# A squared-ReLU MLP in exact-float passes: two interleaved block loops, or two phases with seven block products

## The chip, the cores and the metric

One core of one Trainium2 chip. The metric is the device time of one execution in microseconds (us); lower is better.

## What is computed

A two-layer decoder step: 1024 prompt tokens and 32 sample tokens (8 sequences of 4), width 1024. Each layer ends in the part that changes:

```
def sq_relu_mlp(xn, w1, w2):            # w1: 1024 x 4096, w2: 4096 x 1024
    return jnp.square(jax.nn.relu(xn @ w1)) @ w2
xp = xp + rmsnorm(sq_relu_mlp(rmsnorm(xp, g[4]), w_ff1[l], w_ff2[l]), g[5])
xs = xs + rmsnorm(sq_relu_mlp(rmsnorm(xs, g[4]), w_ff1[l], w_ff2[l]), g[5])
```

## The kernel before

The kernel is a row of stages; a stage is a block of five instruction streams (TensorE, ScalarE, VectorE, SyncE for the DMAs, GpSimd) that wait for each other on semaphores, each stream in the order in which it is written. The residual `G.x` (8 tiles of 128 prompt tokens and one of 32 sample tokens, 1024 wide) stays in SBUF. All of float32's precision is kept by splitting each operand into a high part (rounded, by ScalarE) and a low part (the rest, by VectorE), and by three matmuls for each product (`times3`, L177 to L181: high by low, low by high, high by high).

`stage_mlp` (L383) runs once for each layer. Its tokens stand in three groups: 384, 384 and 256+32. A group has 32 steps, one for 128 hidden columns each, 96 steps in all:

- `up(s)` (L465): 8 x 3 matmuls of the group's width (384 or 288 columns) give 128 hidden columns in one PSUM bank. `rectify` (L552, ScalarE) and `square` (L673, VectorE) make the hidden activations, `round_hidden` (L560) and `low_hidden` (L684) split them.
- `down(s)` (L478): for each token tile and each half of the output 3 matmuls of 512 columns add into 6 PSUM banks (18 matmuls; 12 in the third group, whose 32 sample tokens go by `down_sample`, L491, once in two steps, in plain float32 from the unsplit w2 tiles).
- TensorE's order is `up(s+1)`, `down(s)`; w1 and w2 come in chunks of two steps (1 MB each). w2 has three chunk buffers, six steps deep (L440), and every group reads both weights again.
- Between groups `tail` (L570 and L690) normalizes the group's tiles and adds them to `G.x`, and TensorE waits for `y_free` (L484).
- Ahead of the first step the tokens of the first group are scaled, transposed (L461), multiplied by the gain (L660) and split (L550, L668); the other groups' are done between the steps.

Round w2 comes two steps ahead: in step s ScalarE runs `round_w2(s + 2)` (L531, L536), VectorE `low_w2(s + 2)` (L647, L650).

`stage_out` (L184) is the projection with residual that stands ahead of the MLP; its SyncE stream loads weights and waits for little else.

Of the kernel before, what the change touches and what calls it, by code (L numbers as in the profile page):

```python
# [19 lines left out]
P = 128  # L20
# [9 lines left out]
H = 8  # L30
# [153 lines left out]
def stage_out(nc, G, name, src, K, weight, gain, scratch=None, rows=False, state=None):  # L184
# [3 lines left out]
    with Stage(nc, name) as S:  # L188
# [21 lines left out]
        @block.sync  # L210
        def _(sp):
            for k in range(kt):
                if k >= 4:
                    sp.wait_ge(w_low, k - 3)
                    sp.wait_ge(sampled, k // 2 - 1)
                sp.dma_start(raw[:, k % 4], weight[k * P:(k + 1) * P, :]).then_inc(w_in[k % 4], 16)
            if state is not None:
                sp.dma_start(G.o["c_s"][0].rearrange("b h v e -> v b h e"),
                             state.rearrange("p (b h e) -> p b h e", b=DB, h=H)).then_inc(state_stored, 16)
                sp.wait_ge(state_stored, 16)  # L220
            sp.dma_start(g, bc(gain.rearrange("(o n) -> o n", o=1), [P, D])).then_inc(gain_in, 16)
            sp.wait_ge(gain_in, 16)

# [159 lines left out]
def stage_mlp(nc, G, name, gain_in, w1, w2, gain):  # L383

    NF = DFF // P
    FC = 2
    RING = 3
    groups = [(3 * i, ROWS[3 * i:3 * i + 3]) for i in range(3)]
    steps = [(g, j) for g in range(3) for j in range(NF)]
    S_ALL = len(steps)  # L390
    halves = [(t, hf) for t in range(NT + 1) for hf in range(2)]
    turn_at = {NF * g + 10 + 3 * q: 6 * (g + 1) + q for g in range(2) for q in range(6)}
    with Stage(nc, name) as S:
        xh, xl = (S.sb(n, [P, 2, KD, 3 * P], F32R) for n in ("xh", "xl"))
        w1b = S.sb("w1b", [P, 2, KD, FC * P])
        w2b = S.sb("w2b", [P, 3, FC, D])
        w1h, w1l = (S.sb(n, [P, RING, KD, P], F32R) for n in ("w1h", "w1l"))
        w2h, w2l = (S.sb(n, [P, RING, D], F32R) for n in ("w2h", "w2l"))
        hh, hl = (S.sb(n, [P, 2, 3 * P], F32R) for n in ("hh", "hl"))
        hf_ = S.sb("hf", [P, 2, 3 * P])  # L400
        relu = S.sb("relu", [P, 2, 3 * P])
        gB = S.sb("g", [P, D])
        y = S.sb("y", [P, 2, D])
        junk = S.sb("junk", [P, D])
        gT = S.sb("gT", [P, KD])
        rs = S.sb("rs", [P, NT + 1])
        scaled = y
        full = S.sb("full", [P, 2, 4, P])
        st = G.st
        stat = G.stat[:, 0:NT + 1]  # L410
        gain_row_in, gain_col_in = S.sem("gain_row_in"), S.sem("gain_col_in")
        w1_in = [S.sem(f"w1_in{i}") for i in range(2)]
        w2_in = [S.sem(f"w2_in{i}") for i in range(3)]
        high1, low1, high2, low2, hidden, rectified, sq_done, rounded, activated, used, sample_used = (
            S.sem(s) for s in ("high1", "low1", "high2", "low2", "hidden", "rectified", "sq_done", "rounded", "activated",
                               "used", "sample_used"))
        meaned, rooted_in, inverted, row_scaled, turned, gained, x_high, x_low = (
            S.sem(s) for s in ("meaned", "rooted_in", "inverted", "row_scaled", "turned", "gained", "x_high", "x_low"))
        squared, rooted, inv, y_free, added, x_squared, s_moved, s_summed, cleared = (
            S.sem(s) for s in ("squared", "rooted", "inv", "y_free", "added", "x_squared", "s_moved", "s_summed", "cleared"))  # L420
# [4 lines left out]
        def width(g):  # L425
            return sum(groups[g][1])

        @block.sync
        def _(sp):
            sp.dma_start(gT[:], gain_in.rearrange("(k p) -> p k", p=P), allow_slow_non_contiguous=True).then_inc(gain_col_in, 16)  # L430
            for c in range(S_ALL // FC):
                cc = c % (NF // FC)
                if c >= 2:
                    sp.wait_ge(low1, FC * (c - 1))
                sp.dma_start(w1b[:, c % 2], w1v[:, :, cc * FC * P:(cc + 1) * FC * P]).then_inc(w1_in[c % 2], 16)
                if c >= 3:
                    sp.wait_ge(low2, FC * (c - 2))
                if c - 3 >= 2 * NF // FC:
                    sp.wait_ge(sample_used, c - 2 - 2 * NF // FC)
                sp.dma_start(w2b[:, c % 3], w2v[:, cc * FC:(cc + 1) * FC, :]).then_inc(w2_in[c % 3], 16)  # L440
                if c == 1:
                    sp.dma_start(gB[:], bc(gain.rearrange("(o n) -> o n", o=1), [P, D])).then_inc(gain_row_in, 16)
            sp.wait_ge(gain_row_in, 16)

        @block.tensor
        def _(pe):
            bank_uses = []

            def bank():
                n = len(bank_uses)  # L450
                if n >= 2:
                    pe.wait_ge(*bank_uses[n - 2])
                return 6 + n % 2

            def turn(e, b):
                t, hf = halves[e]
                r = ROWS[t]
                pe.wait_ge(row_scaled, t + 1)
                for k in range(4):
                    kk = 4 * hf + k  # L460
                    ins = nc.tensor.transpose(G.ps[:, b, k * P:k * P + r], scaled[0:r, t % 2, kk * P:(kk + 1) * P],  # L461
                                              G.ident[0:r, 0:r])
                ins.then_inc(turned, 1)

            def up(s):  # L465
                g, j = steps[s]
                w = width(g)
                pe.wait_ge(low1, s + 1)
                if j == 0:
                    pe.wait_ge(x_low, 6 * (g + 1))  # L470
                b = bank()
                bank_uses.append((rectified, s + 1))
                for k in range(KD):
                    ins = times3(nc, G.ps[:, b, 0:w], w1h[:, s % RING, k, :], w1l[:, s % RING, k, :],
                                 xh[:, g % 2, k, 0:w], xl[:, g % 2, k, 0:w], k == 0, k == KD - 1)
                ins.then_inc(hidden, 1)

            def down(s):  # L478
                g, j = steps[s]
                pe.wait_ge(low2, s + 1)  # L480
                pe.wait_ge(activated, s + 1)
                for i in range(3 if g < 2 else 2):
                    if g and j == 0:
                        pe.wait_ge(y_free, 3 * (g - 1) + i + 1)  # L484
                    for n in range(2):
                        tok, half = slice(i * P, (i + 1) * P), slice(n * 512, (n + 1) * 512)
                        ins = times3(nc, G.ps[:, 2 * i + n, :], hh[:, s % 2, tok], hl[:, s % 2, tok],
                                     w2h[:, s % RING, half], w2l[:, s % RING, half], j == 0, j == NF - 1)
                ins.then_inc(used, 1)

            def down_sample(s):  # L491
                if s == 2 * NF + 1:
                    pe.wait_ge(y_free, 6)
                c = s // FC
                for q in range(2):
                    for n in range(2):
                        o = 64 * q + 32 * n
                        ins = nc.tensor.matmul(G.ps[o:o + NS, 4, :], hf_[:, (s - 1 + q) % 2, 2 * P:2 * P + NS],  # L498
                                               w2b[:, c % 3, q, n * 512:(n + 1) * 512], start=(s == 2 * NF + 1),
                                               stop=(s == S_ALL - 1), tile_position=(0, o))  # L500
                ins.then_inc(sample_used, 1)

            keep_warm(nc, G, 7, 9)
            for e in range(6):
                turn(e, e)
            keep_warm(nc, G, 7, 4)
            up(0)
            for s in range(S_ALL):
                if s + 1 < S_ALL:
                    up(s + 1)  # L510
                if s in turn_at:
                    e = turn_at[s]
                    b = bank()
                    bank_uses.append((gained, e + 1))
                    turn(e, b)
# [3 lines left out]
            if name == "mlp0":  # L519
                keep_warm(nc, G, bank(), 16)  # L520

        @block.scalar
        def _(act):
            def round_w1(s):
                c = s // FC
                act.wait_ge(w1_in[c % 2], 16 * (c // 2 + 1))
                if s >= RING:
                    act.wait_ge(hidden, s - RING + 1)
                nc.scalar.copy(w1h[:, s % RING], w1b[:, c % 2, :, (s % FC) * P:(s % FC + 1) * P]).then_inc(high1, 1)  # L529

            def round_w2(s):  # L531
                c = s // FC
                act.wait_ge(w2_in[c % 3], 16 * (c // 3 + 1))
                if s >= RING:
                    act.wait_ge(used, s - RING + 1)
                nc.scalar.copy(w2h[:, s % RING], w2b[:, c % 3, s % FC, :]).then_inc(high2, 1)  # L536

            def scale(t):
                r = ROWS[t]
                if t >= 2:  # L540
                    act.wait_ge(turned, 2 * (t - 1))
                nc.scalar.activation(scaled[0:r, t % 2, :], G.x[0:r, t, :], ACT.Copy, scale=stat[0:r, t:t + 1]).then_inc(row_scaled, 1)  # L542

            def round_x(e):
                t, hf = halves[e]
                r, g, i = ROWS[t], t // 3, t % 3
# [3069 lines left out]
```

## Time and profile before

| | us |
|---|---|
| median of 3 runs (lowest, highest) | 3617.06 (3616.76, 3617.72) |
| span of the profiled execution | 3618.8 |
| first MLP stage | 1200.7 to 1994.0 |
| second MLP stage | 2811.6 to 3605.9 |
| TensorE matmul busy | 3306.3 (91%) |
| VectorE busy, ScalarE busy | 1765.0 (49%), 1492.6 (41%) |
| data moved | 341.94 MB, mean 94 GB/s |

Of the profiled execution the span, from the first to the last instruction, is the time at hand; it is 1.7 us above the median of the three runs. "Busy" of TensorE counts overlapping matmuls by their length in the pipeline, so what a matmul costs is read from the distance of two starts. A stage's time is from its first SyncE instruction to the first of the next stage.

### The profile page before, as it was taken

How to read it: one execution, taken by the hardware profiler on the slowest of the kernel's cores; microseconds unless marked ns; L12 is line 12 of the kernel's file. 1: busy time of each engine (PE TensorE's matmuls, PEld its weight loads, DVE VectorE, ACT ScalarE, POOL GpSimd, SP SyncE). 2: the span in 40 equal slices, each digit the busy share in tenths (PEclk: the TensorE clock that was granted, in tenths of full speed). 3: DMA queues.
4: the chain of work that ended last, by engine and by line, in shares of the span. 5: the costliest groups of instructions: out<-in, count | busy, mean ns of one | idle time of the engine just before them, and what ended most of it. 6: DMA issues, size and time to landing. Idle time of an engine off the chain costs nothing. (4 is left out here: it accounts for less than half of the span.)

```text
span 3618.8 us, 44774 instructions
## 1 busy us (share of the span) xinstructions
PE 3306.3 (91%) x17479; PEld 2593.1 (72%) x17479; DVE 1765.0 (49%) x3075; ACT 1492.6 (41%) x2581; POOL 156.1 (4%) x168
## 2 busy tenths in 40 slices
PE   8869988876988999999999999998988999999996
PEld 6724643444786799899887677675786799899785
DVE  5576996623335444444444431066335444444443
ACT  6454553622344433433443431154334433433443
POOL 0021110033000000000000000012000000000000
PEclk9989998997989999999999999998999999999998
DMA  3123104056031433333352210012120433333353
GB/s 105 24 61 84 47 23 131 1 192 239 1 119 39 133 130 117 122 134 117 128 163 82 65 35 25 23 25 81 33 96 30 157 128 117 123 133 117 128 163 106
DMA packets 226199, 341.94 MB, mean 94 GB/s; under 512 B 34376, under 2 KB 163120, under 8 KB 225989
## 3 DMA queue, kind: packets, MB, share of 16 engines
q1 hardware_dynamic: 214212, 297.13, 25.4%
q0 software_dynamic: 11776, 41.95, 3.5%
q8 instruction: 140, 2.29, 0.3%
q14 instruction: 71, 0.57, 0.1%
HBM read 328.56 MB, written 10.19 MB: 94 GB/s over the span
## 5 line engine op out<-in xcount | busy, mean ns | idle before, releaser
L650 DVE TENSOR_TENSOR s_mlp_w2l<-s_mlp_w2b,s_mlp_w2h 128x1024 fp32r<-128x1024 f32 x192 | 235.2, 1226 | 582.3 <-ACT s_mlp_w2h L536 582.3
L179 PE MATMUL ps<-s_mlp_xl,s_mlp_w1h 128*128 128x384 f32 (+1 forms) x1536 | 497.3, 324 | 1.9 <-DVE s_mlp_xl L668 1.9
L181 PE MATMUL ps<-s_mlp_xh,s_mlp_w1h 128*128 128x384 f32 (+1 forms) x1536 | 494.3, 322 | 0.0
L180 PE MATMUL ps<-s_mlp_xh,s_mlp_w1l 128*128 128x384 f32 (+1 forms) x1536 | 493.6, 321 | 0.0
L536 ACT CAST s_mlp_w2h<-s_mlp_w2b 128x1024 fp32r<-128x1024 f32 x192 | 201.5, 1050 | 586.5 <-PE ps L181 586.4
L179 PE MATMUL ps<-s_mlp_w2l,s_mlp_hh 128*128 128x512 f32 x1024 | 404.5, 395 | 20.5 <-DVE s_mlp_hl L687 16.2
L181 PE MATMUL ps<-s_mlp_w2h,s_mlp_hh 128*128 128x512 f32 x1024 | 402.1, 393 | 0.0
L180 PE MATMUL ps<-s_mlp_w2h,s_mlp_hl 128*128 128x512 f32 x1024 | 402.1, 393 | 0.0
L179 PEld LDWEIGHTS ps<-s_mlp_xl,s_mlp_w1h 128*128 128x128 f32 x1536 | 288.3, 188 | 34.6 <-issue 28.4
L180 PEld LDWEIGHTS ps<-s_mlp_xh,s_mlp_w1l 128*128 128x128 f32 x1536 | 288.3, 188 | 6.2
L181 PEld LDWEIGHTS ps<-s_mlp_xh,s_mlp_w1h 128*128 128x128 f32 x1536 | 288.2, 188 | 0.0
L644 DVE TENSOR_TENSOR s_mlp_w1l<-s_mlp_w1b,s_mlp_w1h 128x1024 fp32r<-128x1024 f32 x192 | 234.4, 1221 | 31.7 <-ACT s_mlp_w1h L529 31.7
L179 PEld LDWEIGHTS ps<-s_mlp_w2l,s_mlp_hh 128*128 128x128 f32 x1024 | 193.2, 189 | 60.2 <-DVE s_mlp_w2l L650 17.2
L181 PEld LDWEIGHTS ps<-s_mlp_w2h,s_mlp_hh 128*128 128x128 f32 x1024 | 193.0, 188 | 41.8
L180 PEld LDWEIGHTS ps<-s_mlp_w2h,s_mlp_hl 128*128 128x128 f32 x1024 | 193.2, 189 | 35.3
L529 ACT CAST s_mlp_w1h<-s_mlp_w1b 128x1024 fp32r<-128x1024 f32 x192 | 200.5, 1044 | 13.7 <-DMA s_mlp_w1b<-w_ff 13.7
L682 DVE TENSOR_TENSOR s_mlp_hf<-s_mlp_relu 128x384 f32<-128x384 f32 (+1 forms) x192 | 100.6, 524 | 185.6 <-PE ps L498 100.8
L558 ACT ACTIVATE s_mlp_relu<-ps 128x384 f32<-128x384 f32 (+1 forms) x192 | 89.0, 464 | 226.0 <-PE ps L181 226.0
L1351 PE MATMUL ps<-xnT,s_convsel_w 128*128 128x352 f32 x576 | 178.9, 466 | 1.3 <-DMA s_convsel_w<-w_in_even 1.3
L1351 PEld LDWEIGHTS ps<-xnT,s_convsel_w 128*128 128x128 f32 x576 | 108.1, 192 | 56.9 <-DMA s_convsel_w<-w_in_even 1.3
L1436 ACT ACTIVATE s_convsel_marks<-s_convsel_marks 128x1024 f32<-128x1024 f32 (+2 forms) x96 | 90.1, 940 | 75.6 <-DVE s_convsel_marks L1537 75.6
L2881 PE MATMUL ps<-xnT,s_qkg_w 128*128 128x352 f32 x384 | 120.0, 474 | 0.0
(564 smaller groups left out, 5815.6 us busy)
## 6 DMA issues: line engine op xcount, KB each, us to landing
s_mlp_w1b<-w_ff SPq DMA_DIRECT2D x96, 1024.0 KB, 6.0
s_mlp_w2b<-w_ff SPq DMA_DIRECT2D x96, 1024.0 KB, 8.1
x_kb<-cache_mem_k SPq DMA_DIRECT2D x16, 512.0 KB, 6.7
x_vb<-cache_mem_v SPq DMA_DIRECT2D x2, 4096.0 KB, 21.3
s_orows_raw<-w_in_odd SPq DMA_DIRECT2D x32, 256.0 KB, 3.1
s_convsel_w<-w_in_even SPq DMA_DIRECT2D x12, 512.0 KB, 3.9
x<-x_prompt SPq DMA_DIRECT2D x8, 512.0 KB, 5.7
ev_mixT<-w_in_even SPq DMA_DIRECT2D x16, 256.0 KB, 4.2
```

Of the source, the lines that this page charges most:

```text
L179: nc.tensor.matmul(out, ah, bl, start=first, stop=False, skip_group_check=True)
L180: nc.tensor.matmul(out, al, bh, start=False, stop=False, skip_group_check=True)
L181: return nc.tensor.matmul(out, ah, bh, start=False, stop=last, skip_group_check=True)
L529: nc.scalar.copy(w1h[:, s % RING], w1b[:, c % 2, :, (s % FC) * P:(s % FC + 1) * P]).then_inc(high1, 1)
L536: nc.scalar.copy(w2h[:, s % RING], w2b[:, c % 3, s % FC, :]).then_inc(high2, 1)
L558: nc.scalar.activation(relu[:, s % 2, 0:w], G.ps[:, b, 0:w], ACT.Relu).then_inc(rectified, 1)
L644: nc.vector.tensor_tensor(w1l[:, s % RING], w1b[:, c % 2, :, (s % FC) * P:(s % FC + 1) * P], w1h.bitcast(F32)[:, s % RING], ALU.subtract). ...
L650: nc.vector.tensor_tensor(w2l[:, s % RING], w2b[:, c % 3, s % FC, :], w2h.bitcast(F32)[:, s % RING], ALU.subtract).then_inc(low2, 1)
L682: nc.vector.tensor_tensor(hf_[:, s % 2, 0:w], v, v, ALU.mult).then_inc(sq_done, 1)
L1351: ins = nc.tensor.matmul(G.ps[:, i % 6, 0:CW], w[:, q % 4, k, :], G.xnT[:, k, c * CW:(c + 1) * CW], start=(k == 0), stop=(k == KD - 1))
L1436: nc.scalar.activation(v, v, ACT.Copy, accum_out=cnt[:, s:s + 1]).then_inc(summed, 1)
L2881: ins = nc.tensor.matmul(G.ps[:, i % 6, 0:CW], w[:, n // 2 % 2, k, (n % 2) * P:(n % 2 + 1) * P], G.xnT[:, k, c * CW:(c + 1) * CW], start=( ...
```

## The change

The MLP becomes two phases.

Phase one, all 1024 prompt tokens by all 4096 hidden columns, in 16 pairs of 256 hidden columns: tokens, hidden columns and the 1024 inputs are each halved, and a pair's 2x2x2 block product is made of 7 block products instead of 8 (sums and differences of blocks of w1 and of x first, combinations of the results after). A product is 4 x 3 matmuls of 512 columns. The sample tokens go in plain float32, in 8 narrow matmuls for each pair (`sample_up`) and 2 small ones (`fold`). ScalarE does relu and square as two operations, in place. The activations (512 columns by 128, 256 KB) are stored to HBM, 4 stores for each pair.

Phase two is `down` alone, with activations and w2 loaded step by step from HBM (tiles in groups of 3, 3 and 2). Each step loads w2 (512 KB) and the activations (192 or 128 KB) into four buffers each. All of x is scaled in place and serves as workspace in phase one, so `stage_out` stores it to HBM first, and it is loaded again in phase two.

```
 stage_out, SyncE:
+            if spilled is not None:
+                for t in range(NT):
+                    sp.wait_ge(added, t + 2)
+                    sp.dma_start(G.xd[:, t, :], G.x[:, t, :]).then_inc(spilled, 16)
 stage_mlp, SyncE:
+            def load_w2(s):
+                f = s % NF
+                if s < 4:
+                    sp.wait_ge(product, N - 6)
+                else:
+                    sp.wait_ge(low2, s - 3)
+                if s - 4 >= 2 * NF:
+                    sp.wait_ge(sample_used, (s - 4 - 2 * NF) // 2 + 1)
+                sp.dma_start(w2b[:, s % 4], w2v[:, f, :]).then_inc(w2_in[s % 4], 16)
+            def load_h(s):
...
+                    sp.wait_ge(low_h, s - 3)
...
+                sp.dma_start(hraw[:, s % 4, 0:n * P], G.hd[f, :, t0 * P:(t0 + n) * P]).then_inc(h_in[s % 4], 16)
...
+            for j in range(CR):
+                sp.wait_ge(stored[j], 16 * len(range(j, 4 * PAIRS, CR)))
+            sp.wait_ge(s_squared, PAIRS)
+            sp.dma_start(gB[:], bc(gain.rearrange("(o n) -> o n", o=1), [P, D])).then_inc(gain_row_in, 16)
+            for s in range(4, S_ALL):
+                load_w2(s)
+                load_h(s)
+                if s % 2 == 0 and s < 20:
+                    t = s // 2 - 2
+                    sp.dma_start(G.x[:, t, :], G.xd[:, t, :]).then_inc(x_in[t], 16)
 TensorE:
+            def multiply(n):
+                p, i = divmod(n, 7)
...
+                pe.wait_ge(w_low, n + 1)
...
+                if i == 2:
+                    pe.wait_ge(u1_kept, p + 1)
+                if i == 6:
+                    pe.wait_ge(combined, 5 * p + 3)
                 for k in range(4):
+                    if n == 0 and k:
+                        warm(8)
+                    if p == 0:
+                        pe.wait_ge(x_low, 7 * k + low_at[i] + 1)
+                    ins = times3(nc, G.ps[:, b, :], slot(n, 0)[:, k], slot(n, 1)[:, k], XB[:, i, 0, k], XB[:, i, 1, k],
+                                 k == 0 and i not in (2, 6), k == 3)
             def down_sample(s):
...
+                        ins = nc.tensor.matmul(G.ps[o:o + NS, 2, :], hs[:, s % NF - 1 + q, :], w2b[:, (s - 1 + q) % 4, n * 512:(n + 1) * 512],
...
                 ins.then_inc(sample_used, 1)
...
             for s in range(S_ALL):
-                if s + 1 < S_ALL:
-                    up(s + 1)
...
                 down(s)
                 if s >= 2 * NF and s % 2:
                     down_sample(s)
 ScalarE, phase one (iteration n):
+                if n + LEAD < N:
+                    round_w(n + LEAD)
+                if i == 1:
+                    act.wait_ge(product, n)
...
+                    nc.scalar.copy(u1, G.ps[:, bank(p, 0), :]).then_inc(u1_kept, 1)
...
+                nc.scalar.activation(c, c, ACT.Relu).then_inc(relued, 1)
+                act.wait_ge(relued, q + 1)
+                nc.scalar.activation(c, c, ACT.Square).then_inc(activated, 1)
 ScalarE, phase two:
             for s in range(S_ALL):
                 if s + 2 < S_ALL:
                     round_w2(s + 2)
+                if s + 1 < S_ALL:
+                    round_h(s + 1)
+                if s in tail_at:
+                    tail(tail_at[s])
+                if s - 1 in tail_at:
+                    square_x(tail_at[s - 1])
 VectorE, ahead of phase one:
+            for k in range(4):
+                low_x(k, 0)
+                dve.wait_ge(gained, 4 * k + 4)
+                sum_x(k, 0, 1, 0)
+                sum_x(k, 1, 3, 1)
...
+                for j in range(3, 7):
+                    low_x(k, j)
...
+            sum_w(1)
+            sum_w(2)
+            sum_w(4)
+            low_w(2)
 VectorE, phase two:
             for s in range(S_ALL):
                 if s + 2 < S_ALL:
                     low_w2(s + 2)
+                if s + 1 < S_ALL:
+                    rest_of_h(s + 1)
+                if s in tail_at:
...
+                    tail(tail_at[s])
```

`LEAD` is 6 products, `N` 112, `NF` 32; `round_h` and `rest_of_h` split a step's loaded activations, and `used_before(s - 1)` (of `round_w2(s)`: `s - 2`) holds them until TensorE has done with the buffer. Ahead of phase one ScalarE scales 5 tiles and VectorE 4, TensorE transposes all prompt tokens in 16 lots, ScalarE multiplies the 16 by the gain and rounds 28 blocks (7 operands by 4 k), and VectorE makes 16 sums and 28 low parts, each 128x512.

## Rows read from the trace of the kernel before

**Rows 1.** The page: span and TensorE's share.
```profile
span 3618.8 us, 44774 instructions
PE 3306.3 (91%) x17479; PEld 2593.1 (72%) x17479; DVE 1765.0 (49%) x3075; ACT 1492.6 (41%) x2581; POOL 156.1 (4%) x168
```
**Rows 2.** Groups by line: busy us, mean ns of one, idle before and releaser.
```profile
L179 PE MATMUL ps<-s_mlp_xl,s_mlp_w1h 128*128 128x384 f32 (+1 forms) x1536 | 497.3, 324 | 1.9 <-DVE s_mlp_xl L668 1.9
L179 PE MATMUL ps<-s_mlp_w2l,s_mlp_hh 128*128 128x512 f32 x1024 | 404.5, 395 | 20.5 <-DVE s_mlp_hl L687 16.2 <-DVE s_mlp_y L702 4.3
L650 DVE TENSOR_TENSOR s_mlp_w2l<-s_mlp_w2b,s_mlp_w2h 128x1024 fp32r<-128x1024 f32 x192 | 235.2, 1226 | 582.3 <-ACT s_mlp_w2h L536 582.3
L536 ACT CAST s_mlp_w2h<-s_mlp_w2b 128x1024 fp32r<-128x1024 f32 x192 | 201.5, 1050 | 586.5 <-PE ps L181 586.4
```
**Rows 3.** Windows: length, busy of PE, PEld, DVE, ACT, POOL; clock, DMA share, GB/s.
```profile
2811.50:2832.00 20.50, 17.40 (x52) 9.43 (x53) 10.80 (x17) 10.13 (x14) 0.00 (x0) 0.83 0.75 242
2832.00:3104.00 272.00, 272.00 (x1391) 248.14 (x1390) 120.55 (x145) 101.67 (x141) 0.00 (x0) 1.00 0.40 131
3393.00:3590.00 197.00, 196.93 (x1192) 163.73 (x1195) 89.97 (x116) 78.68 (x115) 0.00 (x0) 0.99 0.44 139
```
**Rows 4.** Timeline of TensorE in the first group: start us, length, line.
```profile
3016.21 0.39 PE L179 MATMUL ps<-s_mlp_w2l,s_mlp_hh 128*128 128x512 f32 x1
...
3020.33 0.33 PE L179 MATMUL ps<-s_mlp_xl,s_mlp_w1h 128*128 128x384 f32 x1
...
3024.17 0.33 PE L180 MATMUL ps<-s_mlp_xh,s_mlp_w1l 128*128 128x384 f32 x1
```
**Rows 5.** Timeline, a stage's ends: SyncE, the first product, the last tails.
```profile
2811.57 0.38 SPq L430 DMA_DIRECT2D s_mlp_gT<-norm_g  x1
...
2831.59 0.47 PE L179 MATMUL ps<-s_mlp_xl,s_mlp_w1h 128*128 128x384 f32 x1
...
3589.82 1.02 ACT L583 ACTIVATE s_mlp_junk<-ps 128x1024 f32<-128x1024 f32 x1 [4.10 <-PE ps L181]
...
3605.88 0.38 SPq L3521 DMA_DIRECT2D out_y_prompt<-x  x1
```
**Rows 6.** Lines by form: operations 512 wide on ScalarE and VectorE.
```profile
L550 ACT CAST s_mlp_xh<-s_mlp_full 128x512 fp32r<-128x512 f32 x32 | 19.8, 620 | 44.9 <-DVE s_mlp_full L660 44.9
L668 DVE TENSOR_TENSOR s_mlp_xl<-s_mlp_full,s_mlp_xh 128x512 fp32r<-128x512 f32 x32 | 22.1, 689 | 14.1 <-ACT s_mlp_xh L550 13.7
```
**Rows 7.** The chain of waits, third group: start us, length, what.
```profile
3397.39 1.00 PE ps L498 x8
...
3410.39 1.00 PE ps L498 x8
```
**Rows 8.** Timeline of SyncE just after the second of these.
```profile
3411.50 0.37 SPq L440 DMA_DIRECT2D s_mlp_w2b<-w_ff  x1
```
**Rows 9.** DMA issues of 512 KB: count, KB, median us to landing.
```profile
s_xq_w<-w_xq SPq DMA_DIRECT2D x8, 512.0 KB, 4.0
...
xnT<-w_xo SPq DMA_DIRECT2D x8, 512.0 KB, 4.6
```
**Rows 10.** Windows of 1 us, columns as in Rows 3: two idle stretches of TensorE.
```profile
1778.00:1779.00 1.00, 0.00 (x0) 0.00 (x0) 1.00 (x2) 1.00 (x2) 0.00 (x0) 0.70 0.00 0
...
1785.00:1786.00 1.00, 1.00 (x4) 0.51 (x3) 0.00 (x0) 0.00 (x0) 0.00 (x0) 0.89 0.00 0
...
3120.00:3121.00 1.00, 0.00 (x0) 0.03 (x1) 1.00 (x3) 1.00 (x2) 0.00 (x0) 1.00 0.80 139
```
**Rows 11.** Timeline of TensorE where the two stretches end.
```profile
1781.24 0.77 PE L179 MATMUL ps<-s_mlp_w2l,s_mlp_hh 128*128 128x512 f32 x1 [5.78 <-DVE s_mlp_hl L687]
...
1782.23 0.63 PE L181 MATMUL ps<-s_mlp_w2h,s_mlp_hh 128*128 128x512 f32 x1
...
1784.79 0.60 PE L181 MATMUL ps<-s_mlp_w2h,s_mlp_hh 128*128 128x512 f32 x1
...
3121.00 0.47 PE L179 MATMUL ps<-s_mlp_w2l,s_mlp_hh 128*128 128x512 f32 x1 [2.30 <-DVE s_mlp_hl L687]
```

More of the change, by code:

```diff
@@ L385, in stage_mlp @@
     NF = DFF // P
[L386 to L389, printed above, removed]
+    PAIRS = NF // 2
+    N = 7 * PAIRS
+    LEAD = 6
+    SLOTS = 8
+    CR = 6
+    B11, B21, T2, T1, T3, B22, T4 = range(7)
+    low_at = {B11: 0, B21: 1, B22: 2, T1: 3, T3: 4, T2: 5, T4: 6}
+    quarter_of = {B11: 0, T1: 0, T3: 1, B21: 2, T4: 2, B22: 3, T2: 3}
+    order_x = (B11, B21, B22, T1, T3, T2, T4)
+    groups = [(0, 3), (3, 3), (6, 2)]
@@ new lines, in stage_mlp @@
+        sums = space[:, 0:2048].rearrange("p (s n) -> p s n", s=4)
+        u1, u2, u4 = (space[:, 2048 + 512 * j:2560 + 512 * j] for j in range(3))
+        cr = space[:, 3584:3584 + 512 * CR].rearrange("p (s n) -> p s n", s=CR)
+        part = space[:, 6656:6912]
+        stmp = space[:, 6912:6976].rearrange("p (f t) -> p f t", f=2)
+        stack = space[:, 6976:6976 + NS]
+        full = [raw[:, 1].rearrange("p k n -> p (k n)").rearrange("p (q n) -> p q n", q=4),
+                H_.rearrange("p (q n) -> p q n", q=4)]
@@ L409, in stage_mlp @@
+        s_scaled = H_[0:NS, 0:D]
+        hs = H_[:, 0:D].rearrange("p (f t) -> p f t", f=NF)
+        xs = H_[:, D:D + KD * NS].rearrange("p (k t) -> p k t", k=KD)
         st = G.st
         stat = G.stat[:, 0:NT + 1]
[L411 to L416, printed above, removed]
@@ L465, in up, with warm @@
[L465 to L476, printed above, removed]
+            def warm(n):
+                for _ in range(n):
+                    nc.tensor.matmul(G.ps[:, 0, 0:256].rearrange("p (a t) -> p a t", a=2), G.ident[:],
+                                     bc(G.ident[:].unsqueeze(1), [P, 2, P]), start=True, stop=True)
@@ new lines, in sample_up @@
+            def sample_up(p):
+                if p == 0:
+                    pe.wait_ge(xs_made, 1)
+                else:
+                    pe.wait_ge(s_rectified, p)
+                pe.wait_ge(w1_in[p % 2], 16 * (p // 2 + 1))
+                for k in range(KD):
+                    o = 32 * (k % 4)
+                    ins = nc.tensor.matmul(G.ps[o:o + NS, 7, 0:2 * P], xs[:, k, :], raw[:, p % 2, k, :], start=(k < 4), stop=(k >= 4),
+                                           tile_position=(0, o))
+                ins.then_inc(sampled, 1)
@@ L478, in down @@
             def down(s):
-                g, j = steps[s]
+                g, f = steps[s]
+                t0, nt = groups[g]
                 pe.wait_ge(low2, s + 1)
[L481 to L484, printed above, removed]
+                pe.wait_ge(low_h, s + 1)
+                for i in range(nt):
+                    t = t0 + i
+                    b = tile_bank(t)
+                    if f == 0:
+                        if t == 0:
+                            pe.wait_ge(combined, 5 * PAIRS - 5)
+                        elif t == 1:
+                            pe.wait_ge(u2_kept, PAIRS)
+                            pe.wait_ge(combined, 5 * PAIRS - 4)
+                        elif t == 2:
+                            pe.wait_ge(combined, 5 * PAIRS - 3)
+                            pe.wait_ge(s_rectified, PAIRS)
+                        elif t == 3:
+                            pe.wait_ge(combined, 5 * PAIRS)
+                        else:
+                            pe.wait_ge(y_free, t - 3)
@@ L519, in _, with used_before @@
             if name == "mlp0":
-                keep_warm(nc, G, bank(), 16)
+                pe.wait_ge(y_free, 6)
+                keep_warm(nc, G, 4, 16)
+        def used_before(eng, s):
+            g, f = divmod(s, NF)
+            if f == 0:
+                eng.wait_ge(tile_done, 3 * g)
+            else:
+                eng.wait_ge(used, (NF - 1) * g + f)
         @block.scalar
         def _(act):
[L524 to L529, printed above, removed]
@@ L570, in tail, with round_h @@
+            def round_h(s):
+                n = groups[steps[s][0]][1] * P
+                if s >= 2:
+                    used_before(act, s - 1)
+                act.wait_ge(h_in[s % 4], 16 * (s // 4 + 1))
+                nc.scalar.copy(hh[:, s % 2, 0:n], hraw[:, s % 4, 0:n]).then_inc(high_h, 1)
             def tail(t):
```

536 lines of the change are left out of this document (331 added, 205 removed).

## The prediction

> **What bounds the kernel now.** I read the page first: TensorE is busy for 91% of the span [rows 1]. The groups by line say with what: the two products of the MLP's loops, while VectorE and ScalarE spend most of their time ahead of the w2 split waiting for it [rows 2]. The windows show it stage by stage: in the second MLP's first group TensorE is busy all of 272 us, VectorE 121 and ScalarE 102, the clock is at full speed, and the DMA engines are 40% busy [rows 3]. So a step costs what its matmuls cost. The distance of two starts is that cost: 18 matmuls of 512 columns take from 3016.21 to 3020.33, 0.229 us each, and 22 of 384 take 3.84 us, 0.1745 each [rows 4]. A stage lasts 3605.88 - 2811.57 = 794 us, of which 20.0 go by before the first product and 16.1 after the last one [rows 5]; the first MLP stage is within 1 us of it. Fewer columns mean less time only if each product still finds its operands.
>
> **The sum for one MLP after the change**, from the stage's start.
>
> *Ahead of the products.* Three small operations on the statistics (0.75 us, an estimate), ScalarE's five scalings (1.1 us each, 1024 wide as those of [rows 2]), a transpose (0.5), four gains and a rounding at 0.6 [rows 6] lead to the first high part at about 9.8. Then VectorE is the longer of the two: 28 low parts and 16 sums, 44 operations, 512 wide. They last 0.69 us [rows 6] and, run back to back, start about 0.61 apart (half of the 1.23 of one twice as wide, [rows 2]); I take 0.64, 28.2 us. ScalarE's 44 operations at 0.62 [rows 6] lie beside them. Two low parts of w1 stand between (1.2 us): the last low part of x is done at 39.2. Product 2 then still needs the sample's x, three sums and its own low part (3.1 us), so it starts at 42.3. Products 0 and 1 lie before it, which makes the head worth 42.3 - 2 x 2.74 = 36.8 us. TensorE stands still for some 4 us just before, so I add 2.5 for a start at the low clock (bounds 0 and 3.6; rows 11 have 4 us at the low clock, which lose 1.9): **39**. The spill of x adds nothing: its last 512 KB go out at the last residual add, ahead of one more squaring (1.0 us, like that of [rows 5]), and land 4.0 to 4.6 us later [rows 9], at 3.6 at the latest, while the sample's scaling ends at 1.9: 0 to 1.7 us, and I take 0, since the stage's start has costs of its own. The scaling moves into place from a buffer, at the same price.
>
> *Phase one.* 112 products x 12 matmuls x 0.2286 = **307** us. Before, the same work was 64 x 24 matmuls of 384 columns (268 us) and 32 x 24 of 288 columns (104 us: a pair of steps is 13.0 us [rows 7], less 24 x 0.2286 and 1.0). The sample's part is 8 + 2 small float32 matmuls for each pair. The nearest row is `down_sample`: 4 matmuls of 512 columns in 1.0 us [rows 7], as many columns in all as the 8 of 256. With 0.4 for the fold, 16 x 1.4 = **22**. The other engines have the time: for a pair of 19.2 + 1.4 us VectorE has 4 sums, 7 low parts, 5 combinations, 16 x 0.69 = 11 us, and ScalarE 7 roundings, 2 copies, 4 relus and 4 squares, 17 x 0.62 = 10.5 us, with one small copy. The relu and the square in place are 8 of those and cost nothing while this cover holds; without it they would be 5 us a pair. The waits inside a pair leave a product's time: u1 is copied within 0.7 us of product 0's end and is asked for 2.74 us later, and the combination ahead of product 6 likewise. The stores and the w1 load are 2 MB in 20 us, about 100 GB/s, below the 131 of the first group now [rows 3]. Each buffer comes back over a pair later.
>
> *Between the phases.* The first w2 tiles can only load in the last pair, and VectorE's combination for the last product stands behind their split: 2 us. After the last product a combination, relu and square stand ahead of the next splits: 0.7. SyncE waits for the last stores, then issues the gain row and only then the loads of step 4: 2 us. Together **5**.
>
> *Phase two, groups 1 and 2.* 64 x 18 x 0.2286 = 263, and 2 for a bank that waits for its tail: **265**. In a step of 4.1 us ScalarE needs 1.05 + 0.48 and VectorE 1.23 + 0.52 (the roundings of w2 by rows 2, of 384 columns by width), in sequence 3.0. That is hidden, with 1.1 to spare.
>
> *Phase two, group 3.* Here is the term that decides. A step has 12 matmuls, 2.74 us, and a pair of steps has `down_sample`, 1.0. w2 has four step buffers instead of three chunks of two, and from step 68 on a load waits for the `down_sample` that reads the buffer: that of step 68 for the one of step 65. But ScalarE rounds w2 two steps ahead and *before* the activations of the next step: at step 66 it stands at `round_w2(68)`, whose data have only just been asked for, and `round_h(67)` is queued behind it; VectorE stands in the same order. Counted from the end of `down_sample(65)`:
> - SyncE issues at 0.1, as now: the sample's matmuls end at 3411.39 and the load stands at 3411.50 [rows 7, 8];
> - 512 KB land 4.0 to 4.6 us later in the medians, some of them queued behind others [rows 9]; alone I take 3.8;
> - w2 high 1.05, w2 low 1.23 [rows 2], activations low 0.4, steps of signalling 0.1: 6.7.
>
> TensorE has done step 66 at 2.74 and stands idle until 6.7. Then come 2.74 and 1.0: a pair takes 10.5 us where its matmuls take 6.5. `round_w2(69)` and `round_h(68)` are in time, so step 68 starts at once, and step 69 waits again. This repeats for the loads of steps 68, 70, ..., 94: 14 pairs.
>
> The clock comes on top. The trace shows an idle stretch of 5.8 us in which the granted clock fell from 2.4 to 1.2 GHz after about 3 us (1.00, then 0.70) and came back only at 1785.2, so that matmuls ran at (1784.79 - 1782.23) / 6 = 0.43 apart for 4 us; a stretch of 2.3 us kept the clock [rows 10, 11]. The new one, 4 us, lies between. Bounds are 0 and 12 x 0.2 = 2.4 us for each pair. I take 0.9, a fall in rather more than half of them that costs some 1.5. The Trainium skill, "TensorE: Matmul & The Clock Gate", section "HAM oscillation — how this bites in real kernels", tells of a loop that waits for a transfer between bursts of matmuls and starts each burst at the low clock. By that the upper bound would hold in each pair.
>
> 14 x 11.4 + 2 x 6.5 + 1.3 for the tails = **174**, where the third group now takes 197 with its `up` [rows 3].
>
> *End.* Tile 6 is done 1.4 us before tile 7 and its tail starts then: 16.1 - 1.4, **15**.
>
> 39 + 307 + 22 + 5 + 265 + 174 + 15 = 827, against 794: **33 us more for each MLP**, 66 for both. On the profiled execution's 3618.8 us that is 3685; its span is 1.7 above the median of the runs, so 3683. What the seven products gain (372 us of `up` become 329, and 11 us go of the 19 that transposes and waits between groups take now: 794 - 36 - 372 - 351 for `down` - 16 for the sample) is given back by a head that is 19 us longer and by 69 us of waits in the third group.
>
> **Rivals.**
> - *The clock falls in no pair.* For it: 2.3 us left it alone, and 4 us isn't 5.8. Against: it fell about 3 us into the long stretch. A pair takes 10.5, and 2 x 14 x 0.9 = 25 us go: 3658. This is my own theory's lower half.
> - *It falls in every pair*, the skill's case above, at the full 2.4: 2 x 14 x 1.5 = 42 us more, 3725.
> - *The third group does not wait* (the other side). If w2 arrives early enough, a pair takes 6.5 and a stage 827 - 14 x 4.9 = 758: 3618.8 - 72 = 3547 in the span, 3545 in the median. For it: the DMA engines are mostly free, and now the same chain costs nothing with buffers six steps deep. Against: the order of the waits forbids it, whatever the DMA's speed. It decides where a pair falls below 9.0 us, since 14 x 2.4 = 34 is the loss; then landing would have to take 2.3 us with no loss of clock, and no row has 512 KB in that.
> - *Seven products don't run at 0.229*, or wait on their operands in phase one. By the rows of the first group, where each matmul also has its own weights, they do; 0.3 us of stall a product would be 34 us for each MLP, 3750. Everything in it has a product's slack, so I hold it unlikely.
>
> **How the numbers follow.** Forecast (a wait in each of 14 pairs, with the clock lost in some): 0.55. No fall: 0.2. Every pair: 0.12. No wait: 0.07. Stalls in phase one: 0.06. The forecast's own range is 3665 to 3705, from the landing (3.6 to 4.6, -6 to +22 us over 28 pairs) and 8 us for the heads. The range takes in the first rival, with its landing at the short end, and most of the second: 3635 to 3722. About 0.2%, 7 us, is what a measurement of this kernel can tell from no change. Slower by more: the first three cases, the stalls and a little less for errors in the smaller terms, 0.89. Within it: 0.03, since the third rival would have to be half right. Faster: 0.08, no wait, or a head and phase one shorter than I sum them.
>
> **What would show it.** In each MLP: the first product of full pace some 37 to 42 us after the stage's first instruction; products 2.74 us apart; steps of the first two groups of phase two 4.1 apart; and in the third, every second step, an idle TensorE of about 4 us ended by the low activations, with ScalarE's rounding of w2 released by its DMA in front of it, and pairs 10.5 to 12.9 us apart. The granted clock there should flicker between 1.00 and 0.5. Pairs of 6.5 us would make the forecast wrong at its root; products further apart than 2.8 us, or VectorE idle in the head, would make single terms wrong.

## The result, and the profile after

The changed kernel takes 3725.98 us, the median of 4 runs (3724.76 to 3727.61); the kernel before takes 3616.91 (4 runs, 3609.61 to 3617.72). The ratio is 1.0304, its interval 1.0289 to 1.0318: 109 us slower. The forecast was 3683, 66 us slower, with a range of 3635 to 3722. The sign, the place and the mechanism came out as forecast, the size did not. The profiled execution took 3724.76, and its span is 1.9 less.

The page, the span and TensorE's share, against [rows 1]:
```profile
span 3722.9 us, 43234 instructions
PE 3294.4 (88%) x16243; PEld 2425.6 (65%) x16243; DVE 1789.0 (48%) x3261; ACT 1575.4 (42%) x2849; POOL 154.6 (4%) x168
```
TensorE issues 1236 instructions fewer and yet is busy only 12 us less. Part of that is the low clock: the same 16243 instructions are busy for 3246.0 us, 48 less, in the run **order** below, whose third group keeps the full clock. The page's costliest groups show what it waits for, against [rows 2]:
```profile
L179 PE MATMUL ps<-s_mlp_w2l,s_mlp_hh 128*128 128x512 f32 x1024 | 425.3, 415 | 110.1 <-DVE s_mlp_hl L886 105.8
...
L713 ACT CAST s_mlp_w2h<-s_mlp_w2b 128x1024 fp32r<-128x1024 f32 x192 | 201.4, 1049 | 592.3 <-PE ps L181 298.4
...
L179 PE MATMUL ps<-s_mlp_XB,s_mlp_W 128*128 128x512 f32 x896 | 364.9, 407 | 16.2 <-DVE s_mlp_W L858 12.1
```
The first row stood at 404.5 us busy and 16.2 waiting for the low activations; now it is 425.3 and 105.8. The same operation of `down`, with the same columns, has gone from 395 to 415 ns. The products of phase one (third row) hardly wait: 16.2 us over both MLPs.

The second MLP by windows, cut at product 2, at the first `down`, after two groups, and at the last matmul; columns as in [rows 3]:
```profile
2860.55:2905.34 44.79, 30.88 (x144) 25.86 (x145) 37.16 (x62) 35.51 (x60) 0.00 (x0) 0.85 0.18 53
2905.34:3243.26 337.92, 336.22 (x1641) 261.59 (x1641) 158.53 (x264) 164.47 (x296) 0.00 (x0) 0.99 0.31 101
3243.26:3512.50 269.24, 266.42 (x1165) 219.34 (x1163) 120.40 (x142) 105.87 (x155) 0.00 (x0) 0.99 0.61 191
3512.50:3696.40 183.90, 132.28 (x501) 85.50 (x500) 51.90 (x69) 46.31 (x73) 0.00 (x0) 0.84 0.32 100
3696.40:3710.27 13.87, 0.01 (x2) 0.00 (x0) 8.49 (x10) 7.03 (x15) 0.00 (x0) 0.66 0.00 1
```
The lengths sum to 849.7; the stage took 794.3 before [rows 5]. The forecast's terms, cut at the same places, are 42.3 up to product 2, 328 up to the first `down` (110 x 2.74, the sample's 22, 2.5 for the low clock at the start and 2 for the first w2), 267.7, 174 and 15. So the misses are +2.5, +9.9, +1.5, +9.9 and -1.1, together 22.7 us in this MLP. Between the head and the end, only the fourth window has TensorE idle for long, 52 us of 184, at a mean granted clock of 0.84. The first MLP looks alike: 44.8 us up to product 2, and in its third group pairs of 12.5 us on average against 12.3.

One pair of steps in that window, in the chain of waits (start us, length, what):
```profile
3529.24 3.63 DMA s_mlp_w2b<-w_ff
3532.95 1.05 ACT s_mlp_w2h L713
3534.03 1.23 DVE s_mlp_w2l L881
3535.26 0.35 DVE s_mlp_hl L886
3535.60 0.14 issue
3535.74 0.47 PE ps L179
...
3540.01 1.32 PE ps L622 x8
3541.39 3.68 DMA s_mlp_w2b<-w_ff
```
This is the loop of the prediction, link by link: the load of step s stands behind the sample's matmuls, ScalarE's rounding behind the load, VectorE's low part behind that, the low activations behind that, TensorE last. From issue to the first matmul it takes 6.50 us (forecast 6.7). But from there to the next issue it takes 3541.39 - 3535.74 = 5.65, where 12 matmuls and the sample's four (eight records in the chain) want 3.8 at the full clock. The pair is 12.15, and 1.9 of it is the clock. The timeline of TensorE shows where two bursts start, the first 12.06 us before the second (idle before and its releaser in brackets), and the matmuls of an undisturbed step between them:
```profile
3523.68 0.77 PE L179 MATMUL ps<-s_mlp_w2l,s_mlp_hh 128*128 128x512 f32 x1 [3.49 <-DVE s_mlp_hl L886]
...
3526.38 0.63 PE L179 MATMUL ps<-s_mlp_w2l,s_mlp_hh 128*128 128x512 f32 x1
...
3530.33 0.40 PE L181 MATMUL ps<-s_mlp_w2h,s_mlp_hh 128*128 128x512 f32 x1
...
3531.70 0.39 PE L181 MATMUL ps<-s_mlp_w2h,s_mlp_hh 128*128 128x512 f32 x1
...
3535.74 0.47 PE L179 MATMUL ps<-s_mlp_w2l,s_mlp_hh 128*128 128x512 f32 x1 [3.65 <-DVE s_mlp_hl L886]
```
The first burst starts with matmuls 0.43 us apart or more (six in 2.70), at 1.2 GHz; the undisturbed step has them 0.228 apart (six in 1.37), at 2.4. The second burst starts at full clock and loses it a microsecond later, as windows of 1 us show (columns as in [rows 3], the clock is the third number from the end):
```profile
3536.00:3537.00 1.00, 1.00 (x6) 0.79 (x6) 0.45 (x1) 0.82 (x2) 0.00 (x0) 1.00 0.00 0
3537.00:3538.00 1.00, 1.00 (x4) 0.80 (x3) 1.00 (x2) 0.00 (x0) 0.00 (x0) 0.56 0.00 0
3538.00:3539.00 1.00, 1.00 (x4) 0.71 (x4) 0.11 (x1) 0.00 (x0) 0.00 (x0) 0.50 0.00 0
...
3541.00:3542.00 1.00, 1.00 (x7) 0.67 (x4) 0.00 (x0) 0.00 (x0) 0.00 (x0) 1.00 0.00 0
```
A fall of the clock came with each of the 28 waits, 14 in each MLP. In 18 it began 0.2 to 1.0 us before the wait ended, in 10 (as here) 1.0 to 1.4 us after. In seven the low stretch was twice as long as in the others, and those pairs took 13.1 to 13.4 us instead of 11.8 to 12.8.

### The profile page after: what moved, and what is told of

Read it like the earlier page. It is cut to its first block and busy times, and to the rows that moved or that the text cites. A ratio compares the mean times of both kernels' runs of the same rounds, so it can differ in the third digit from the quotient of the medians.

```text
span 3722.9 us, 43234 instructions
## 1 busy us (share of the span) xinstructions
PE 3294.4 (88%) x16243; PEld 2425.6 (65%) x16243; DVE 1789.0 (48%) x3261; ACT 1575.4 (42%) x2849; POOL 154.6 (4%) x168
## 5 line engine op out<-in xcount | busy, mean ns | idle before, releaser
L179 PE MATMUL ps<-s_mlp_w2l,s_mlp_hh 128*128 128x512 f32 x1024 | 425.3, 415 | 110.1 <-DVE s_mlp_hl L886 105.8
L181 PE MATMUL ps<-s_mlp_w2h,s_mlp_hh 128*128 128x512 f32 x1024 | 418.4, 409 | 0.0
L180 PE MATMUL ps<-s_mlp_w2h,s_mlp_hl 128*128 128x512 f32 x1024 | 417.0, 407 | 0.0
L179 PE MATMUL ps<-s_mlp_XB,s_mlp_W 128*128 128x512 f32 x896 | 364.9, 407 | 16.2 <-DVE s_mlp_W L858 12.1
L181 PE MATMUL ps<-s_mlp_XB,s_mlp_W 128*128 128x512 f32 x896 | 356.3, 398 | 0.0
L180 PE MATMUL ps<-s_mlp_XB,s_mlp_W 128*128 128x512 f32 x896 | 354.0, 395 | 0.0
L180 PEld LDWEIGHTS ps<-s_mlp_w2h,s_mlp_hl 128*128 128x128 f32 x1024 | 204.1, 199 | 41.4
L179 PEld LDWEIGHTS ps<-s_mlp_XB,s_mlp_W 128*128 128x128 f32 x896 | 169.4, 189 | 68.2 <-issue 18.0
L875 DVE TENSOR_TENSOR x<-x,ps 128x512 f32<-128x512 f32 x128 | 88.0, 688 | 233.2 <-PE ps L181 233.2
L181 PEld LDWEIGHTS ps<-s_mlp_XB,s_mlp_W 128*128 128x128 f32 x896 | 169.4, 189 | 42.4
L180 PEld LDWEIGHTS ps<-s_mlp_XB,s_mlp_W 128*128 128x128 f32 x896 | 169.3, 189 | 38.1
L697 ACT CAST s_mlp_W<-x 128x512 fp32r<-128x512 f32 x128 | 78.5, 616 | 100.6 <-PE ps L181 89.5
L179 PE MATMUL ps<-s_orows_wl,s_orows_sh 128*128 128x512 f32 x256 | 103.0, 402 | 1.9 <-DVE s_orows_sl L3009 1.9
L3116 PEld LDWEIGHTS ps<-xnT,s_qkg_w 128*128 128x128 f32 x384 | 74.6, 196 | 41.1 <-issue 3.5
```

Source lines behind the costliest of these rows:

```text
L179: nc.tensor.matmul(out, ah, bl, start=first, stop=False, skip_group_check=True)
L180: nc.tensor.matmul(out, al, bh, start=False, stop=False, skip_group_check=True)
L181: return nc.tensor.matmul(out, ah, bh, start=False, stop=last, skip_group_check=True)
L697: nc.scalar.copy(slot(m, 0), operand(m)).then_inc(w_high, 1)
L875: nc.vector.tensor_tensor(cr[:, q % CR], (u1, 0, u4, u4, u2)[j], G.ps[:, bank(p, (1, 0, 3, 4, 3)[j]), :], ALU.add).then_inc(combined, 1)
L3116: ins = nc.tensor.matmul(G.ps[:, i % 6, 0:CW], w[:, n // 2 % 2, k, (n % 2) * P:(n % 2 + 1) * P], G.xnT[:, k, c * CW:(c + 1) * CW], start=( ...
```

## The experiments

The theory was that two things together make the loss: in-order queues in which the activations of the next step stand behind a rounding of w2 whose data are late, and the clock that falls in the wait. A first rival was that the transfer itself is too slow for a third group of 2.74 us steps; a second, that the sample's matmuls and not the order set the pace. "Pair" below is the distance of two `down_sample` in the third group. A second time behind "against" is the kernel before, measured beside that run. A time without a range is one execution; executions of one kernel differ by up to 13 us (**both**), so single ones are judged by their pairs.

**order.** The activations of step s + 1 go ahead of the w2 of step s + 2 on both engines.
```diff
-                if s + 2 < S_ALL:
-                    round_w2(s + 2)
                 if s + 1 < S_ALL:
                     round_h(s + 1)
+                if s + 2 < S_ALL:
+                    round_w2(s + 2)
...
-                if s + 2 < S_ALL:
-                    low_w2(s + 2)
                 if s + 1 < S_ALL:
                     rest_of_h(s + 1)
+                if s + 2 < S_ALL:
+                    low_w2(s + 2)
```


> Only the order of two operations is swapped on ScalarE and on VectorE in phase two: the split of the next step's activations stands ahead of the split of w2 two steps on. Theory (the queue order makes the wait): the activations of each odd step are ready at once, w2 of step s+2 is ready about 6.3 us after the sample's matmuls, inside the 6.5 us that the pair's matmuls take, so pairs of the third group fall from 12.4 to 6.5 to 7 us, the clock there stays at full speed, a stage takes some 770 us and the whole 3560 to 3580, below the kernel before. Rival (four buffers are too few whatever the order, the load itself is late): pairs of 8 us or more, 3610 or more. Rival (neither): 3725.

Measured: 3565.22 (3561.18 to 3568.41) against 3614.94, ratio 0.9859 (0.9843 to 0.9876). The chain of waits has TensorE alone, and a pair takes 6.67:
```profile
3443.86 0.99 PE ps L622 x8
...
3450.53 1.00 PE ps L622 x8
...
3457.20 1.00 PE ps L622 x8
```
Its third group by windows is 109.3 us instead of 183.9, at a clock of 1.00, and its second MLP takes 771.5:
```profile
3430.31:3539.60 109.29, 106.83 (x513) 73.14 (x511) 54.24 (x71) 48.71 (x77) 0.00 (x0) 1.00 0.53 169
```
The load is asked for no earlier than before, and ScalarE still waits for it in the timeline:
```profile
3448.68 1.05 ACT L713 CAST s_mlp_w2h<-s_mlp_w2b 128x1024 fp32r<-128x1024 f32 x1 [4.30 <-DMA s_mlp_w2b<-w_ff]
```
but nothing that TensorE needs soon is queued behind it: TensorE has a step and a `down_sample` in hand. So the transfer was fast enough, and the order of two calls in each queue was worth 161 us.

**deep.** The order as changed, but six buffers for w2 (`w2b`, its semaphores, and the waits of `load_w2`), so that a load is asked for earlier.
```diff
-        w2b = S.sb("w2b", [P, 4, D])
+        w2b = S.sb("w2b", [P, 6, D])
...
-                    sp.wait_ge(low2, s - 3)
-                if s - 4 >= 2 * NF:
-                    sp.wait_ge(sample_used, (s - 4 - 2 * NF) // 2 + 1)
+                    sp.wait_ge(low2, s - 5)
+                if s - 6 >= 2 * NF:
+                    sp.wait_ge(sample_used, (s - 6 - 2 * NF) // 2 + 1)
```


> The order is left alone, w2 gets six step buffers instead of four, so that its load is asked for one pair earlier. Theory: the data are there when ScalarE asks, and the same 28 waits go: pairs of 6.5 to 7 us, 3560 to 3580. If this gains and the swapped order doesn't, depth alone was the cause; if both gain the same, the wait needs both the short ring and the order. Rival: if transfers compete, nothing or less than 60 us comes back.

Measured: 3572.36, and the pairs are 6.67 again:
```profile
3449.68 1.00 PE ps L622 x8
...
3456.35 1.00 PE ps L622 x8
```
Either link of the loop, cut alone, ends it.

**warm and warm4.** Eight (then four) float32 matmuls of 256 columns into a bank that nobody reads, queued ahead of each of the 14 waiting steps; the wait stays. They compute nothing that is used.
```diff
             for s in range(S_ALL):
+                if s >= 2 * NF + 3 and s % 2 and s < S_ALL - 1:
+                    for _ in range(8):
+                        nc.tensor.matmul(G.ps[:, 3, 0:256].rearrange("p (a t) -> p a t", a=2), G.ident[:],
+                                         bc(G.ident[:].unsqueeze(1), [P, 2, P]), start=True, stop=True)
                 down(s)
```


> Everything stays but eight float32 matmuls of 256 columns (3.4 us) stand in each of the 14 waits per MLP, on a free bank, so that TensorE is never idle for long. Theory (the wait is 3.65 us and the granted clock's fall costs the rest): the clock stays at full speed, pairs fall from 12.4 to 10.3 to 10.6 us, 28 x 1.9 = 53 us less, 3665 to 3680. Rival (the pairs are long for another reason, such as late w2 of the next step): pairs stay at 12 or more, 3725.

> As the run with eight filling matmuls in each wait, with four (1.7 us), which leaves about 1.9 us of idle TensorE in front of each odd step, w2's ring and the order as in the changed kernel. Theory (the clock falls only for the long idle stretch; the kernel before kept it through 2.3 us): pairs as with eight, 10.3 to 10.7 us, about 3679. Rival (any wait that the matmuls don't fill costs the clock): pairs of 11.5 to 12.4, 3700 to 3725.

Measured: 3678.99 with eight, 3684.17 with four, against 3725.98. With eight the chain of waits has pairs of 10.4 (mean of the 28: 10.7, against 12.4 in the changed kernel; 28 x 1.7 = 48, and the time fell by 47):
```profile
3503.38 0.99 PE ps L622 x8
3507.33 3.46 PE ps L652 x16
3513.82 1.00 PE ps L622 x8
3517.78 3.46 PE ps L652 x16
3524.16 1.04 PE ps L622 x8
```
That is the forecast's pair without a fall, 10.5. TensorE's waits for the low activations (us in total, times, longest) shrank to almost nothing while the loop kept its length, and in neither MLP does the granted clock fall between the first and the last pair. So it is the clock and not the length of the loop that this run changed:
```profile
PE ps L179 <- DVE s_mlp_hl L890: 11.8, 25, 1.4
```
With four, the 28 waits are 1.7 to 2.4 us each. In 7 of the 28 pairs the clock fell, and those took 11.8 to 12.5; the others took 10.4 to 11.0:
```profile
PE ps L179 <- DVE s_mlp_hl L890: 56.3, 33, 2.4
```
So the falls of the changed kernel cost 1.7 us a pair on average (1.9 in the pair shown above), and an idle time of some 1.9 us (56.3 less the few outside, over 28) did not always keep the clock. The outcome lies between what was expected and its rival: most pairs kept the clock, a quarter did not.

**scalar_only.** Only ScalarE's half of the swap in **order**.
```diff
-                if s + 2 < S_ALL:
-                    round_w2(s + 2)
                 if s + 1 < S_ALL:
                     round_h(s + 1)
+                if s + 2 < S_ALL:
+                    round_w2(s + 2)
```


> Only ScalarE's order in phase two is swapped, VectorE's stays. Theory (the wait stands in both queues): ScalarE rounds the activations early, but VectorE still stands at the low part of w2, which waits for the late load, with the low part of the activations behind it: pairs stay at about 12, 3715 to 3726. Rival (ScalarE's queue alone makes the wait): pairs of 6.7, 3565.

Measured: 3725.04 against 3620.68, pairs of 11.7 to 13.2, and the wait as in the changed kernel:
```profile
PE ps L179 <- DVE s_mlp_hl L886: 105.4, 33, 3.8
```
VectorE's queue holds the same trap by itself: its `low_w2` waits for ScalarE's rounding, and `rest_of_h` is queued behind it. The other half, VectorE's order alone, was not run.

**nosample.** `down_sample`, the waits on it and the copies' wait are left out, so the sample's rows are not computed; the order is as changed.
```diff
-                if s - 4 >= 2 * NF:
-                    sp.wait_ge(sample_used, (s - 4 - 2 * NF) // 2 + 1)
...
-                if s >= 2 * NF and s % 2:
-                    down_sample(s)
...
-                    act.wait_ge(sample_used, NF // 2)
```


> The sample's matmuls of phase two and the waits of the w2 loads on them are left out, so the sample rows of the MLP are not computed; all else stays, the order too. Theory (it is the wait of the load on the sample's matmuls that makes the data late): w2 buffers come free with their low part, two steps earlier, and a pair is two steps of 2.74 us: 14 x 6.9 + 2 = 98 us less for each MLP, about 3530. Rival (the order alone makes the wait, whoever frees the buffers): pairs stay above 9 us, 3630 or more.

Measured: 3545.06. The loop is gone, as the theory says, but the third group takes 95.4 us for 32 steps:
```profile
3419.93:3515.33 95.40, 92.03 (x384) 69.69 (x383) 53.96 (x69) 47.77 (x74) 0.00 (x0) 1.00 0.60 187
```
That is 2.98 a step on average and not 2.74, some 15 us over both MLPs, which is the distance to the 3530 that I expected. The first three steps take 3.4 to 4.1; the others take 2.81 to 2.99. The timeline shows why for these: ScalarE's rounding of w2 starts at 3452.10, when a buffer comes free, VectorE's low part (1.22) and the low activations (0.42) follow in this order, and the next step of TensorE starts at 3454.89, with the next rounding. The three in a row and the signalling take longer than 12 matmuls. That the sample's matmuls would hide this in the changed kernel is my reading; no run shows it.

**relu_only.** On **order**: ScalarE's square in phase one is left out, so the hidden activations are the relu alone.
```diff
-                nc.scalar.activation(c, c, ACT.Relu).then_inc(relued, 1)
-                act.wait_ge(relued, q + 1)
-                nc.scalar.activation(c, c, ACT.Square).then_inc(activated, 1)
+                nc.scalar.activation(c, c, ACT.Relu).then_inc(activated, 1)
```


> On top of the swapped order, ScalarE's square is left out of phase one, so the prompt's hidden activations are relu alone and not squared. Theory (ScalarE's second operation is wholly covered): a pair of phase one stays at 21.25 us and the time within 5 us of the swapped order alone, 3560 to 3570. Rival (relu and square as two operations cost on the way to the stores or through ScalarE's queue): up to 16 x 4 x 0.62 us = 40 us for each MLP come back.

Measured: 3562.67. A pair of phase one, from one `sample_up` to the next in the chain (sixteen records for its eight matmuls), stays at 21.25:
```profile
2884.72 1.00 PE ps L546 x16
...
2905.96 1.00 PE ps L546 x16
...
2927.21 1.00 PE ps L546 x16
```
The second operation in place is wholly covered, as forecast.

**xb_pairs and w_planes.** In phase one two matmuls start 0.2333 us apart instead of 0.2286. I tried the place of the operands, each on **order**: the high and low half of a moving block side by side, or the stationary ones in two separate planes.
```diff
-        XB = first.enter_context(nc.sbuf_tensor(f"s_{name}_XB", [P, 7, 2, 4, 512], F32R))
+        XB = first.enter_context(nc.sbuf_tensor(f"s_{name}_XB", [P, 7, 4, 2, 512], F32R))
```
```diff
-        W = S.sb("W", [P, SLOTS, 2, 512], F32R)
+        W = S.sb("W", [P, 2, SLOTS, 512], F32R)
```


> On top of the swapped order, the high and low parts of a block of x stand next to each other in SBUF (2 KB apart instead of 8), nothing else changes. In phase one the matmuls of 512 columns stand 231, 231 and 238 ns apart, in phase two 227. Theory (the place of the moving operand makes the difference): 227 in phase one as well, 1344 x 6 ns = 9 us less in each MLP. Rival (it doesn't): the same 233 on average, time within 5 us of the swapped order alone.

> On top of the swapped order, the high parts of w1's blocks stand in one plane of eight buffers and the low parts in another (16 KB apart instead of 2). Theory (the place of the stationary operand makes the 231, 231, 238 ns of phase one): another spacing, 227 at best, 9 us less in each MLP. Rival: no change in spacing or time.

Measured: 3561.59 and 3571.51, both with pairs of 21.25 and with spacings of about 231, 231 and 238 ns in turn. Neither place matters, and the cause of the slower pace stays open. One difference between the two loops was not tried: phase one adds 12 matmuls in a row into one PSUM bank, phase two 3.

**both.** The order of **order** with the buffers of **deep**, to see whether a better kernel than **order** is at hand.

> The swapped order and six buffers together. Theory: each alone has taken away all 28 long waits (pairs of 6.67 us are the matmuls' own time), so together they bring almost nothing more than the swapped order alone: the few pairs of 7 to 8 us that it still had, some 4 us in all, 3555 to 3568, faster than the kernel before by 1.3 to 1.7%. Rival (the two act on different waits): 3540 or less.

Measured: 3566.94 (4 executions, 3557.99 to 3570.86) against 3620.68, ratio 0.9852 (0.9832 to 0.9871). Every pair but the first of an MLP (7.95) takes 6.67, where **order** has a few of 7 to 8.2. The two times can't be told apart, and the swap alone needs no memory: **order** is the version to keep, 1.4% under the kernel before.

## Why the prediction was right and wrong

**Right: the loop.** Its 14 turns in each MLP, its links and their lengths (6.50 against 6.7 us, landing 3.63 to 3.68 against 3.8, idle 3.5 to 3.9, once 4.3, against 4.0) were all read from the kernel and the rows of before. Three runs show it as cause: cut at the queues (**order**), at the buffers (**deep**) or at the sample's matmuls (**nosample**), it ends. **scalar_only** shows that VectorE's queue alone is enough to close it.

**Wrong: the clock term.** The prediction took "0.9, a fall in rather more than half of them that costs some 1.5". This is the step that failed: the clock fell in all 28 waits, and the falls cost 1.7 us each on average (by **warm**; 1.9 in the pair shown). A pair measured 12.4 instead of 11.4: 28 us over both MLPs, two thirds of the 43 us by which the forecast was low. The bounds, 0 and 2.4, held it; the choice between them did not. It weighed a 2.3 us stretch that kept the clock and a 5.8 us one that lost it, and took the middle. The trace of before has nearer rows, which the prediction did not use. Outside the MLPs' loops, 15 idle stretches of TensorE last 2.5 to 5 us and begin at the full clock. Behind 13 of them the clock fell, at the latest 1.5 us after the stretch had ended (once in the next idle stretch). Two kept it (3.57 us from 2448.97, 3.28 from 2677.82). One that lost it lies between three-product matmuls of 512 columns, like those here. Below are a window ahead of it, its end in the timeline, and a window behind it:
```profile
2515.00:2526.00 11.00, 11.00 (x53) 8.78 (x51) 5.21 (x7) 6.20 (x13) 0.00 (x0) 1.00 0.00 0
...
2528.66 0.50 PE L179 MATMUL ps<-s_odd_out_wl,s_odd_out_sh 128*128 128x512 f32 x1 [2.67 <-DVE s_odd_out_sl L347]
...
2529.00:2530.00 1.00, 1.00 (x4) 0.76 (x3) 0.00 (x0) 0.97 (x3) 0.00 (x0) 0.67 0.00 0
```
So a stretch of 2.67 us had already cost the clock, and these rows speak for a fall behind most waits of 4 us. The Trainium skill, "TensorE: Matmul & The Clock Gate", section "HAM oscillation — how this bites in real kernels", describes a loop with a transfer between bursts that loses the clock each time. This trace agrees, 28 times in 28, though in 10 of them a burst's first matmuls still ran at the full clock. The rule deserved more than its 0.12. The outer range ended at 3722, short of the prediction's own rival at 3725, so it left no room for that case.

**Wrong, by less: phase one's pace.** "112 products x 12 matmuls x 0.2286" took its spacing from [rows 4]. The timeline of the changed kernel has six distances in 1.40 us, 0.2333:
```profile
2955.30 0.40 PE L179 MATMUL ps<-s_mlp_XB,s_mlp_W 128*128 128x512 f32 x1
...
2956.70 0.40 PE L179 MATMUL ps<-s_mlp_XB,s_mlp_W 128*128 128x512 f32 x1
```
Over 1320 matmuls this is 6 us, and the sample with its fold takes 21.25 - 84 x 0.2333 = 1.65 a pair instead of 1.4, 4 us more. That is about the second window's 9.9, and 20 us over both MLPs. Together with the clock it is the whole miss: 28 + 20, less 5 for the smaller terms and for what differs ahead of the MLPs (the first MLP stage starts at 1191.5 instead of 1200.7). It is no stall, and from product 2 on phase one's waits are absent as forecast.

**The rival at 3725 hit by a cancellation.** It priced a fall at 2.4 in each pair. Measured, the falls cost 1.7 to 1.9, and phase one's pace filled the gap to 3726. That its time is right is luck. In the same way the rival without a wait, 3545, would have been 3565 with phase one's pace put right, and that is what **order** measured.

**Right: what is covered.** The relu and square in place (**relu_only**), the stores and loads of phase one, groups 1 and 2 (269.2 against 267.7) and the end (13.9 against 15).

**Wrong, and small: u1 in the head.** Product 2 came 2.5 us late, though the last low part of x was on time (38.7 against 39.2). "u1 is copied within 0.7 us of product 0's end" is what failed there. The timeline has ScalarE's copy of u1, and product 2, which needs it:
```profile
2904.67 0.58 ACT L778 COPY x<-ps 128x512 f32<-128x512 f32 x1
...
2905.34 0.49 PE L179 MATMUL ps<-s_mlp_XB,s_mlp_W 128*128 128x512 f32 x1 [2.31 <-DVE s_mlp_W L858]
```
Product 0's last matmul started at 2899.84. The copy stands in ScalarE's queue behind six roundings of w1 blocks, and the first of them waits until 2901.12 for VectorE's sums. The timeline puts product 2's wait down to VectorE, whose low part was done by 2902.5; the copy ends at 2905.25. Without this wait product 2 could have followed product 1 at 2902.9, which is the forecast's 42.3. It is the same trap on a smaller scale, read from trace and code and not tested by a run.

**Where the expected gain went.** Once the wait is gone, the two-phase form with its seven products is worth 794.3 - 771.5 = 23 us for each MLP, as **order** shows. The changed kernel gives back 78 for each: by the pairs 14 x (12.4 - 6.8), of which some 24 is the clock (14 x 1.7) and 54 the wait.

## What to carry to other kernels

Where engines run ahead of TensorE on in-order queues, ask of each instruction that may wait for a transfer what is queued behind it, and put the work that is needed sooner first, on every engine of the chain: swapped on ScalarE's queue only, nothing was gained. When a resource is shared with a late reader (here the raw w2, kept for the sample's matmuls), its release sets the start of the next load, so either depth or order must cover the landing. And price an idle stretch of TensorE with the clock it may cost: here each 3.7 us of waiting came with a further 1.7 us lost to slow matmuls. Look for idle stretches of that length in the trace at hand and count how many lost the clock.

## What the runs showed of the hardware that I had not expected

- The clock fell in every wait of 3.5 to 4.3 us between bursts of 24 matmuls of 512 columns, 28 of 28, though a stretch of 2.3 us had left it alone in the kernel before [rows 10, 11]. With the idle time cut to about 1.9 us by four filling matmuls it still fell in 7 of 28 pairs, with eight in none.
- The fall need not come in the wait: after the one that ends at 3535.74 TensorE ran at full clock until 3537 and then at 0.56 and 0.50. Ten of the 28 falls began 1.0 to 1.4 us after the wait's end.
- Matmuls of 512 columns with weights of their own, in the same three-product form, start 0.2333 us apart in phase one (in a pattern of 231, 231, 238 ns) and 0.2267 to 0.228 in phase two. Moving either operand changed nothing. Why is open.
